# A fourth gate-up weight buffer in the place of the residual rows, in the mixture-of-experts stages of a two-layer trunk

## The diff under test

`x` is stored to DRAM (`x_parked`) in the routing, its place serves as a fourth gate-up buffer during the experts, and it is loaded back behind the last weights. The gate-up weights of expert q go to buffer (0, 1, 3, 2)[q % 4], those of the last four to 0, 1, 2, 0. The third expert joins the unsorted ones: its gate-up load needs no `order`, and goes to the place of `x` once `x` has been turned, scaled and stored. The number of blocks stays 84. Down weights keep three buffers.

```diff
-FIXED, FULL, LARGE = 2, 2, 14
+FIXED, FULL, LARGE = 3, 2, 13
-TURNS, LAST_FULL = 12, 18
+TURNS, LAST_FULL = 12, 17
+PARKED = 3
+GU_AT = [(0, 1, PARKED, 2)[q % 4] for q in range(NE - 4)] + [0, 1, 2, 0]
+GU_USE = [GU_AT[:q].count(GU_AT[q]) for q in range(NE)]
+GU_BEFORE = [max((n for n in range(q) if GU_AT[n] == GU_AT[q]), default=None) for q in range(NE)]
@@ moe
-        wgu = [first_gate_up(k), wgu12[:, 0, :, :], wgu12[:, 1, :, :]]
+        wgu = [first_gate_up(k), wgu12[:, 0, :, :], wgu12[:, 1, :, :], x[:, :, :]]
@@ moe, block.sync
             sp.dma_start(k.token_slot.rearrange("(p n) a -> p (n a)", p=P), pad[:]).then_inc(padded, 16)
+            sp.dma_start(k.x_parked, x[:]).then_inc(x_stored, 16)
             load_down(sp, 1, 1)
             for n in range(2):
                 sp.wait_ge(h_stored[n], 16 * NT // 4)
-            load_gate_up(sp, 1, 1)
+            load_gate_up(sp, 1, GU_AT[1])
+            sp.wait_ge(x_turned, NT - EARLY)
+            sp.wait_ge(h_ready, NT)
+            sp.wait_ge(x_stored, 16)
+            load_gate_up(sp, 2, GU_AT[2])
             sp.wait_ge(order_ready, 1)
-            for q in range(FIXED, NE):
-                e = sp.value_load(order[0:1, q:q + 1], min_val=0, max_val=NE - 1)
-                if q == 2:
-                    sp.wait_ge(y_index, 1)
-                else:
-                    sp.wait_ge(gu_done, last_of[q - 3] + 1)
-                load_gate_up(sp, e, q % 3)
-                if q == 2:
-                    sp.wait_ge(over_ready, 1)
-                else:
-                    sp.wait_ge(d_done, last_of[q - 3] + 1)
-                load_down(sp, e, q % 3)
+            sp.wait_ge(y_index, 1)
+            load_gate_up(sp, expert_at(3), GU_AT[3])
+            sp.wait_ge(over_ready, 1)
+            load_down(sp, 2, 2)
+            for q in range(3, NE):
+                if q + 1 < NE:
+                    sp.wait_ge(gu_done, last_of[GU_BEFORE[q + 1]] + 1)
+                    load_gate_up(sp, expert_at(q + 1), GU_AT[q + 1])
+                sp.wait_ge(d_done, last_of[q - 3] + 1)
+                load_down(sp, expert_at(q), q % 3)
+            sp.wait_ge(gu_done, last_of[max(q for q in range(NE) if GU_AT[q] == PARKED)] + 1)
+            sp.dma_start(x[:], k.x_parked).then_inc(k.x_back[layer], 16)
@@ moe, block.gpsimd
             for q in range(FIXED):
                 gather(q)
             pool.wait_ge(h_index, 2)
-            gather(2)
@@ moe, block.tensor, gate_up
-                    pe.wait_ge(gu_loaded[q % 3], 16 * (q // 3 + 1))
+                    pe.wait_ge(gu_loaded[GU_AT[q]], 16 * (GU_USE[q] + 1))
@@ moe, block.vector, before the sum of layer 1 (and the same in conformer, for layer 0)
+                dve.wait_ge(k.x_back[1], 16)
```

More of the change, by code:

```diff
@@ L146, in build @@
             self.token_slot = nc.dram_tensor("token_slot", (MAX_OVER * P, 1), I32).ap()
+            self.x_parked = nc.dram_tensor("x_parked", (P, NT, D), F32).ap()
+            self.x_back = [ctx.enter_context(nc.semaphore(f"x_back{layer}_")) for layer in range(2)]
             self.hbuf = nc.dram_tensor("h_rows", (T, D), F32).ap()
@@ L1069, in moe @@
         dve_link, pool_link = sem("m_dve_link"), sem("m_pool_link")
-        gu_loaded = [k.dma_sems[layer]["gu_loaded0"]] + [sem(f"gu_loaded{p}_") for p in range(1, 3)]
+        gu_loaded = [k.dma_sems[layer]["gu_loaded0"]] + [sem(f"gu_loaded{p}_") for p in range(1, 4)]
         wd_loaded = [k.dma_sems[layer]["wd_loaded0"]] + [sem(f"wd_loaded{p}_") for p in range(1, 3)]
-        zeroed = sem("zeroed")
+        zeroed, x_stored = sem("zeroed"), sem("x_stored")
         gathered = [k.dma_sems[layer][f"gathered{n}"] for n in range(XB)]
@@ L1112, in _, with expert_at @@
                 sp.wait_ge(h_stored[n], 16 * NT // 4)
-            load_gate_up(sp, 1, 1)
-            sp.wait_ge(order_ready, 1)
-            for q in range(FIXED, NE):
-                e = sp.value_load(order[0:1, q:q + 1], min_val=0, max_val=NE - 1)
-                if q == 2:
-                    sp.wait_ge(y_index, 1)
-                else:
-                    sp.wait_ge(gu_done, last_of[q - 3] + 1)
-                load_gate_up(sp, e, q % 3)
-                if q == 2:
-                    sp.wait_ge(over_ready, 1)
-                else:
-                    sp.wait_ge(d_done, last_of[q - 3] + 1)
-                load_down(sp, e, q % 3)
+            load_gate_up(sp, 1, GU_AT[1])
[3 more added lines that the diff above has]
+            load_gate_up(sp, 2, GU_AT[2])
+            sp.wait_ge(order_ready, 1)
+            def expert_at(q):
+                return sp.value_load(order[0:1, q:q + 1], min_val=0, max_val=NE - 1)
+            sp.wait_ge(y_index, 1)
[10 more added lines that the diff above has]
+            sp.dma_start(x[:], k.x_parked).then_inc(k.x_back[layer], 16)
             if layer == 0:
@@ L1368, in gate_up @@
                                        xT[:, q % 2, j, TB * tl:TB * tl + TB],
-                                       wgu[q % 3][:, j, :].rearrange("p (a f) -> p a f", a=2)[:, :, P * g:P * g + P],
+                                       wgu[GU_AT[q]][:, j, :].rearrange("p (a f) -> p a f", a=2)[:, :, P * g:P * g + P],
                                        start=(j == 0), stop=(j == KD - 1))
@@ L1610, in _ @@
             turns_over(dve, over)
+            if layer == 1:
+                dve.wait_ge(k.x_back[1], 16)
             for i in range(NT if layer == 1 else 0):
@@ L2102, in convolve @@
                             between(n, step - 1)
+            dve.wait_ge(k.x_back[0], 16)
             for i in range(NT):
```

## What the kernel has to compute

```python
def hierarchical_moe(h, ...):              # h = rms_norm(x), 1024 x 1024
    g_sel = argmax(h @ w_group + b_group)                # 1 of 4 groups
    top_v, top_i = top_k(expert logits of that group, 2) # 2 of 8 experts
    # rows sorted by expert, then for each expert e:
    gu = xb @ w_gate_up[e]                 # 1024 x 1024 weights, 4 MB
    y = (silu(gu[:, :512]) * gu[:, 512:]) @ w_down[e]    # 512 x 1024 weights, 2 MB
    # each row times its gate, added up by token
x = x + hierarchical_moe(rms_norm(x), ...)
```

## The kernel as it stood

| | |
|---|---|
| median of 3 executions | 2100.13 us (2082.68 to 2100.52) |
| the profiled execution: its time | 2083.14 us |
| its span in the trace | 2081.3 us |
| granted TensorE clock, mean | 0.957 |
| PE / DVE / ACT / POOL busy | 90% / 42% / 21% / 21% of the span |
| expert stages, first to last gate-up product | from 565.6 us in layer 0; to 2038.3 us in layer 1 |
| L1367, gate-up products | 419.0 + 213.3 us |
| L1382, down products | 213.8 + 107.1 us |
| HBM read / written | 491.31 MB / 34.65 MB |

### One profiled run, no edit

How to read it: one execution, slowest core, us unless ns; L and a number is a source line. 1 busy time by engine, 2 the same in 40 slices (tenths; PEclk the granted TensorE clock), 3 DMA queues, 4 the chain that set the end, 5 groups by cost and what they waited for, 6 DMA issues and landing times. The chain is left out here.

```text
span 2081.3 us, 47130 instructions
## 1 busy us (share of the span) xinstructions
PE 1879.5 (90%) x20636; PEld 1153.3 (55%) x20636; DVE 882.7 (42%) x1980; ACT 429.2 (21%) x965; POOL 427.1 (21%) x546
## 2 busy tenths in 40 slices
PE   7899999998699998898969999799969999898992
PEld 5666667664566655555635444345546665555651
DVE  2665565565721111111116899893271111111114
ACT  3332322234311110110114122143411111010110
POOL 2111100111222332222213011120222232221220
PEclk9999999999799999999989999899979999999996
DMA  9100000030699999999968455512289999999996
GB/s 312 37 1 1 1 0 0 0 122 17 254 377 423 422 424 426 425 425 425 421 250 254 100 110 127 121 31 81 81 326 401 416 424 424 428 422 424 423 390 257
DMA packets 89992, 520.60 MB, mean 250 GB/s; under 512 B 23062, under 2 KB 46666, under 8 KB 72384
## 3 DMA queue, kind: packets, MB, share of 16 engines
q1 hardware_dynamic: 63976, 457.76, 53.7%
q0 software_dynamic: 24064, 51.45, 9.0%
q10 hardware_dynamic: 1752, 8.44, 1.0%
HBM read 491.31 MB, written 34.65 MB: 253 GB/s over the span
## 5 line engine op out<-in xcount | busy, mean ns | idle before, releaser
L1367 PE MATMUL ps<-wgu,xT 128*32 128x256 f32 x7168 | 419.0, 387 | 35.1 <-issue 35.1
L1532 DVE TENSOR_TENSOR hh<-sg,ps 128x128 f32<-128x128 f32 x168 | 66.5, 396 | 704.5 <-ACT sg L1189 704.1
L1367 PEld LDWEIGHTS ps<-wgu,xT 128*32 128x32 f32 x7168 | 238.7, 112 | 192.2 <-issue 56.6
L1252 POOL DMA_INDIRECT y_rows<-my,yidx x168 | 166.6, 992 | 736.5 <-ACT my L1183 729.2
L1367 PE MATMUL ps<-early_gu,xT 128*32 128x256 f32 x3584 | 213.3, 392 | 14.9 <-issue 12.3
L1382 PE MATMUL ps<-wd,hhT 128*32 128x256 f32 x3584 | 213.8, 379 | 0.0
L1189 ACT ACTIVATE sg<-ps 128x128 f32<-128x128 f32 x168 | 46.6, 277 | 687.1 <-PE ps L1367 687.1
L1367 PEld LDWEIGHTS ps<-early_gu,xT 128*32 128x32 f32 x3584 | 118.9, 113 | 97.5 <-issue 27.7
L1382 PEld LDWEIGHTS ps<-wd,hhT 128*32 128x32 f32 x3584 | 119.6, 110 | 73.8
L2098 DVE SCALAR_TENSOR_TENSOR conv<-dd,par,conv 128x256 f32<-128x256 f32 (+1 forms) x255 | 131.5, 593 | 0.2
L787 PE MATMUL ps<-hn,early_gu 128*128 128x128 f32 x1024 | 116.8, 275 | 0.0
(11 more groups left out here) (344 smaller groups left out, 2110.9 us busy)
## 6 DMA issues: line engine op xcount, KB each, us to landing
wgu<-in_moe_w_gate_up SPq DMA_DIRECT2D x42, 4096.0 KB, 31.6
early_gu<-in_moe_w_gate_up SPq DMA_DIRECT2D x22, 4096.0 KB, 30.8
wd<-in_moe_w_down SPq DMA_DIRECT2D x42, 2048.0 KB, 29.9
early_wd<-in_moe_w_down SPq DMA_DIRECT2D x22, 2048.0 KB, 29.0
early_wd<-in_conv_w_pw SPq DMA_DIRECT2D x22, 512.0 KB, 5.5
conv<-prod POOLq DMA_DIRECT2D x20, 512.0 KB, 4.5
h_rows<-wgu ACTq DMA_DIRECT2D x8, 1024.0 KB, 3.9
early_gu<-in_w_in SPq DMA_DIRECT2D x2, 2048.0 KB, 16.7
```

The source lines that it names most:

```text
L1252: pool.indirect_dma_start(out=y_quarters, out_offset=bass.IndirectOffsetOnAxis(ap=yidx[:, tl, q:q + 1], axis=0), in_=y[:, n % YB, :], in_o ...
L1367: mm = pe.matmul(ps[TB * g:TB * g + TB, GU + n % 2, 0:2 * P].rearrange("p (a f) -> p a f", a=2), xT[:, q % 2, j, TB * tl:TB * tl + TB], wg ...
L1532: tt(hh[:, n % 2, :].rearrange("q (k f) -> q k f", k=KF), by_k(sg[:, n % 2, :]), by_k(ps[:, GU + n % 2, P:2 * P]), ALU.mult).then_inc(hh_r ...
```

## Timing with the edit

New time over old: 1.0068, so slower.

| | before | after |
|---|---|---|
| median of 20 executions | 2095.39 us (2079.36 to 2102.95) | 2106.28 us (2101.28 to 2113.81) |
| ratio after to before, 95% interval | | 1.0068 (1.0046 to 1.0091) |
| span of the profiled execution | 2081.3 us | 2105.4 us |
| granted clock, mean | 0.957 | 0.948 |
| HBM read / written | 491.31 / 34.65 MB | 499.70 / 43.04 MB |

The change makes the kernel 0.7% slower; I had forecast a small gain. The rest, 12.8 us, agrees with the medians, 10.9 us apart, and with the ratio, which is worth about 14 us.

What follows compares the result with a forecast made beforehand. It took both expert stages as bound by weight transfers at 425 GB/s; 9 and 5 us off the two streams, about 14 us off a time between 2083 and 2100, gave 2082 us, range 2058 to 2106.

Steps and rivals of the forecast that it cites:

- The stages are bound by transfers: Both expert stages: DMA engines always busy mid-stage at 425 GB/s, TensorE idle 6 to 7 us in 50.
- A stage bound by transfers absorbs a late first gather: Expert stages: a first gather landing some us later is made up by fewer stalls later, so costs nothing.
- The gather lands some us later: Stage starts: the first expert's gather, 5.59 us on an almost free queue, shares engines with the early load, landing some us later.
- 9 and 5 us off the streams: Weight streams: one gate-up load moved before the tables saves 9 us in layer 0, 5 to 6 us in layer 1.
- The store may cost 1 or 2 us: Routing: the store of x, 9.9 us, falls beside the stores of the rows and may cost each layer 1 or 2 us.
- The return costs nothing: End of the stage: loading x back behind the last weights, under the last experts' products, costs nothing.
- an overflow turn: Stage end, if an expert has more rows than its place: an extra turn costs about 40 us, giving 2120 us.
- the way I had mentioned in passing and dismissed: Stage starts: the first gather shares engines with the early load and lands some us later, absorbed by fewer stalls.
- The rival, that the stage itself is slowed by waits for gathers: Expert stages, posed with the experiments: TensorE waits 59 to 66 us for gathers behind a fuller weight stream; no chance given.

## Review

### Why the prediction failed

The forecast was 2082 us, a gain of about 14 us from an earlier stream of weights. Measured were 2106.28 us against 2095.39 before, ratio 1.0068 (1.0046 to 1.0091). The main cause: the first gathers of both expert stages now share the transfer engines with 4 MB loads that were out of their way before, or nearly so: the early load, and the load of expert 1, which the store of x delays by 8 to 9 us. So the start (from the first gather's issue to the first gate-up product) is 10.7 us longer in layer 0 and 7.2 us in layer 1, while the stages behind it (to the last down products) are only 2.0 and 5.1 us shorter.

- **"The stages are bound by transfers": held.** With the 4.2 MB store of x moved into the stage and the start left as it was, the stages became 9.0 and 10.2 us longer (518.2 and 516.8 us against 509.2 and 506.6), what those bytes take at 425 GB/s.
- **"A stage bound by transfers absorbs a late first gather": this step failed.** The stream of weights has a bound on how far it may run ahead of the computation, and late rows reach it in two ways. The down load of the third expert waits for the last table of the routing, which VectorE makes behind its copies of the first two experts' rows: it left at 590.99 us in layer 0 instead of 577.64, and the transfer engines, with all that had been issued done, were 0.02 busy from 585 to 591 us. The load behind it waits for a buffer that TensorE must empty; with TensorE 10.4 us late, it left at 597.07 us, only 1.3 us earlier than the same expert's load before. From 580 to 600 us the engines were 0.58 busy, where they had been 1.00: most of what had been loaded early was given back in a pause of 8.4 us. Both waits end late by the same rows, and no run separates them. That nothing is absorbed shows most plainly with the store of x alone added to the kernel before: layer 1's start was 10.2 us longer, and its stage 506.8 us against 506.6. And with the early load of the change held until the first gathers had landed, layer 0's first product was back at 565.9 us (576.0 in the changed kernel) with a stage of 506.4 us against 507.2; the kernel's ratio to before was 1.0043 (1.0005 to 1.0081) instead of 1.0068.
- **"The gather lands some us later": mis-sized.** In layer 0 the rows of the first gather were there 15.3 us after its issue, instead of 4.3; in layer 1 12.8 us instead of 5.59, and the second gather took 20.64 us. The forecast called the queue beside the 5.59 us almost free, but the engines were 0.91 busy from 1520 to 1530 us, with the end of expert 1's load: 5.59 us was the time beside the end of a load, not the time on a free queue. With the store left out and the early load in, layer 1's start was 18.8 us against 8.7. The Trainium skill, "DMA: Bandwidth & Descriptors", section "Queues, rings and completion order", says that each engine serves its queues in turn, a packet at a time. The trace agrees in that from 1550 to 1560 us the gathers' queue moved 0.48 MB beside 3.87 MB on that of the weights; being served in turn did not make the first gather quick, since it landed 24 us after the two loads, 8.4 MB together, had been issued.
- **"9 and 5 us off the streams": mis-sized.** The stages became 2.0 and 5.1 us shorter. The one case where the early load had landed before the gather was issued gave 6.8 us in layer 0 (stage 502.4 us, in the changed kernel without the store of x, with its routing at the low clock), and 6.2 us against the same kernel at the same clock with the load held. With the load not early and no store, the fourth buffer gave next to nothing: stages of 508.6 and 509.8 us against 509.2 and 506.6.
- **"The store may cost 1 or 2 us": wrong in layer 1.** Added alone to the kernel before it gave 1.0046 (1.0009 to 1.0084), about 10 us. The routing of layer 1 itself grew by 1.0 us (33.7 us against 32.7), as forecast; the rest came by another way. It delays the stores of the normed rows, and with them the load of expert 1, by 8 to 9 us. In layer 0 that load still goes out 8 us before the gather (start +0.5 us); in layer 1 it goes out 1 us before it (start +10.2 us). I had looked for idle time of the engines, and not at what waits for the transfers that share it. The costs of the store and of the early load do not add up: each alone makes layer 1's start 15 to 19 us, and both together 15.9.
- **"The return costs nothing": nearly.** From the last down products to the first load of the results took 10.4 us in layer 0 instead of 7.6, and 10.1 to 10.5 us in every kernel that brings x back behind the weights, 7.6 in those that do not; in layer 1 it took the same within 0.6 us. No run isolates this.
- **The way to the other side that I named, an overflow turn, did not happen.** Three unsorted experts alone gave 1.0003 (0.9964 to 1.0043). The kernel came out slower by the way I had mentioned in passing and dismissed.
- **The rival, that the stage itself is slowed by waits for gathers, fell.** TensorE waits 31.5 us for gathers in layer 0 of the changed kernel, where it had waited 24.9 us for weights, as I read it. But 13.8 us of these belong to the first two gathers, and the stage is not longer for the others: 507.2 us against 509.2, and 501.5 against 506.6 in layer 1.
- **What stays open.** All 20 times of the changed kernel lie between 2101 and 2114 us, while the kernel before has a lower group (2079 to 2088 us), which the 14 us lost would put at 2093 to 2102. Whether the change also makes TensorE's clock fall more often in the routing was not tried.

### What to carry to other kernels

Before filling an idle stretch of the transfer engines, look up which small transfer on the critical path comes next, and whether the new bytes will have landed by its issue: here a 4 MB load issued 8 us ahead of the first gather made the start 0.5 us longer, and the same load 1 us ahead of it, 10.2 us. A stage bound by transfers does not absorb a late start when its loads wait for buffers that the late engines must empty, or for a table that stands behind the late work in an engine's program; the late start comes back as a pause of the stream. And a transfer put in an idle stretch delays the others of that stretch: follow what waits for those.

### What the runs showed of the hardware

- TensorE's clock in the routing comes out in two ways, with the same TensorE instructions ahead of it. In the kernel before, in layer 0, the granted clock stayed at 1.00 (2.4 GHz) from 515 to 535 us; in the profile of the changed kernel without the store of x it fell to 0.50 (1.2 GHz) after 520 us and stayed there, and the first gather was issued 15.3 us later, at 573.2 us. TensorE had been busy 4.20 and 3.90 us of 510 to 515 us, and 2.52 and 2.83 of the next five. Before, then without the store:

```profile
515.00:520.00 5.00, 2.52 (x22) 2.32 (x22) 2.48 (x4) 3.95 (x5) 3.83 (x5) 1.00 0.52 147
520.00:525.00 5.00, 5.00 (x48) 5.00 (x48) 1.34 (x3) 4.58 (x4) 3.97 (x17) 1.00 0.97 393
525.00:530.00 5.00, 5.00 (x48) 5.00 (x48) 2.53 (x4) 4.59 (x4) 1.75 (x9) 1.00 0.66 269
```

```profile
515.00:520.00 5.00, 2.83 (x24) 2.63 (x25) 2.48 (x4) 4.25 (x6) 4.13 (x5) 1.00 0.56 164
520.00:525.00 5.00, 5.00 (x32) 5.00 (x31) 1.29 (x2) 4.58 (x4) 3.90 (x18) 0.63 1.00 408
525.00:530.00 5.00, 5.00 (x26) 5.00 (x25) 1.29 (x2) 4.59 (x3) 1.50 (x9) 0.50 0.62 257
```

  In layer 1 of the changed kernel the same costs 11 us (44.0 us from the routing's start to the first gather, against 32.7; with the store left out and the early load held it took 44.1 in one profile). The profiles that show it are all of kernels with the fourth buffer. The 20 times of the kernel before lie in two groups, 2079 to 2088 us and 2095 to 2103 us, about as far apart as these two losses; that the one explains the other is likely but was not tried. A single profile can fall on either side, so spans of two profiles are compared here stretch by stretch.
- A store of 4 MB (with a 2 MB load behind it) made a store of 1 MB on another queue take 13.78 us, where in the kernel before these took 3.8 us at the least and 5.2 at the most.
